# Issuing the experts' second-half weights after the first gathers, and norming the last two heads inside the projection

**Trace summary.** The page is one execution under the profiler, slowest core; times in us unless marked ns, Lnnn a source line. Parts: engine busy times, 40 slices in busy tenths (PEclk is TensorE's granted clock), DMA queues, the critical chain, the costliest instruction groups (busy, mean ns, idle before and its releaser), DMA issues. The chain is left out here.

```text
span 2453.6 us, 26623 instructions
## 1 busy us (share of the span) xinstructions
PE 2096.4 (85%) x10044; PEld 1566.1 (64%) x10044; DVE 1113.7 (45%) x1530; ACT 697.3 (28%) x1021; POOL 319.3 (13%) x299
## 2 busy tenths in 40 slices
PE   5988994878878996899929999997897658999999
PEld 2766762322246774788817888885675436788887
DVE  3433333111135678665483544334487343544333
ACT  2331131111124443112123322222443452422222
POOL 1331011111123430323101000000000110100000
PEclk9998696999989998899969999999998879999999
DMA  8155026999931221000002333331221002333331
GB/s 314 52 184 187 1 69 262 418 424 423 417 142 48 90 86 51 1 1 1 1 17 79 93 103 94 94 99 56 77 77 52 0 0 69 94 95 96 95 100 52
DMA packets 61937, 283.12 MB, mean 115 GB/s; under 512 B 9984, under 2 KB 11296, under 8 KB 52512
## 3 DMA queue, kind: packets, MB, share of 16 engines
q1 hardware_dynamic: 53072, 266.95, 30.9%
q0 software_dynamic: 6256, 11.03, 1.2%
q10 hardware_dynamic: 2528, 4.01, 0.5%
HBM read 280.90 MB, written 14.68 MB: 120 GB/s over the span
## 5 line engine op out<-in xcount | busy, mean ns | idle before, releaser
L307 PE MATMUL ps<-ff_hhi,ff_whi 128*128 128x512 f32 x704 | 276.9, 393 | 8.5 <-DVE ff_hlo L2486 8.3
L2404 DVE TENSOR_TENSOR ff_wlo<-ring,ff_whi 128x1024 fp32r<-128x1024 f32 x132 | 163.4, 1238 | 247.5 <-ACT ff_whi L2400 247.5
L309 PE MATMUL ps<-ff_hlo,ff_whi 128*128 128x512 f32 x704 | 275.4, 391 | 0.0
L308 PE MATMUL ps<-ff_hhi,ff_wlo 128*128 128x512 f32 x704 | 275.4, 391 | 0.0
L2400 ACT ACTIVATE ff_whi<-ring 128x1024 fp32r<-128x1024 f32 x132 | 139.2, 1055 | 321.7 <-PE ps L309 299.9
L1451 PE MATMUL ps<-w_up,hgT 128*64 128x512 f32 x576 | 145.2, 657 | 45.4 <-DMA w_up<-experts 45.4
L307 PEld LDWEIGHTS ps<-ff_hhi,ff_whi 128*128 128x128 f32 x704 | 133.2, 189 | 38.2 <-DVE ff_wlo L2404 10.2
L308 PEld LDWEIGHTS ps<-ff_hhi,ff_wlo 128*128 128x128 f32 x704 | 133.2, 189 | 28.1 <-issue 0.5
L309 PEld LDWEIGHTS ps<-ff_hlo,ff_whi 128*128 128x128 f32 x704 | 133.0, 189 | 27.9
L307 PE MATMUL ps<-ff_ahi,ff_whi 128*128 128x512 f32 x352 | 136.9, 389 | 0.0
L308 PE MATMUL ps<-ff_ahi,ff_wlo 128*128 128x512 f32 x352 | 136.9, 389 | 0.0
(11 more groups left out here) (553 smaller groups left out, 4135.1 us busy)
## 6 DMA issues: line engine op xcount, KB each, us to landing
ring<-stream SPq DMA_DIRECT2D x276, 512.0 KB, 3.6
w_up<-experts SPq DMA_DIRECT2D x36, 2048.0 KB
mix<-experts SPq DMA_DIRECT2D x18, 1024.0 KB, 19.9
hn<-experts SPq DMA_DIRECT2D x18, 1024.0 KB, 21.1
yrow<-y_dram SPq DMA_DIRECT2D x4, 1024.0 KB, 8.0
tab<-table POOLq DMA_DIRECT2D x1, 2528.5 KB, 12.3
res<-xT ACTq DMA_DIRECT2D x1, 2048.0 KB, 18.6
h_dram<-mix SPq DMA_DIRECT2D x4, 512.0 KB, 11.3
```

Of the source, the lines that this page charges most:

```text
L307: pe.matmul(out, w_hi, a_hi, start=start, stop=False)
L308: pe.matmul(out, w_lo, a_hi, start=False, stop=False)
L309: return pe.matmul(out, w_hi, a_lo, start=False, stop=stop)
L2404: ve.tensor_tensor(w_lo[:, j % 2, :], ring[:, (B0 + j) % SLOTS, :], w_hi[:, j % 2, :].bitcast(F32), ALU.subtract).then_inc(blocks_done, 1)
```

**Old kernel.**

- median of 3 runs: 2438.69 us (2437.46 to 2439.86)
- the profiled execution, its own time: 2455.42 us
- its span in the trace: 2453.6 us
- mean granted TensorE clock: 0.921
- PE busy: 2096.4 us (85%)
- DVE busy: 1113.7 us (45%)
- ACT busy: 697.3 us (28%)
- POOL busy: 319.3 us (13%)
- DMA, mean over the span: 115 GB/s

**Computes.**

```python
def hier_moe(h, w_rg, w_re, w_e_in, w_e_out):      # 32 experts, 2 for each token
    t = h.reshape(-1, D)
    pg = jax.nn.softmax((t @ w_rg), axis=-1)
    gp, gi = lax.top_k(pg, 1)
    ...
    def body(acc, inp):
        wi, wo, ge = inp                           # wi 1024 x 512, wo 256 x 1024
        a, u = jnp.split(t @ wi, 2, axis=-1)
        return acc + ((jax.nn.silu(a) * u) @ wo) * ge[:, None], None

def l2_norm(x):
    xf = x.astype(jnp.float32)
    return xf * lax.rsqrt(jnp.sum(xf * xf, axis=-1, keepdims=True) + EPS)

def gdn_mixer(hn, w_in, conv_w, ...):              # 8 heads of 128
    proj = hn @ w_in
    ...
    qkv = jax.nn.silu(causal_depthwise_conv(qkv, conv_w))
    q, k, v = jnp.split(qkv, [GDN_KDIM, 2 * GDN_KDIM], axis=-1)
    q = l2_norm(heads(q, GDN_DK))
    k = l2_norm(heads(k, GDN_DK))
    ...
```

**Patch.** It has four parts. In the routing stage the first `w_down` issues go from behind the stores to the head of the next block's sync queue, behind a wait for both first gathers. In the same stage VectorE counts the extra slots of an expert with one comparison and one reduction where it took seven comparisons, and makes the token list ahead of the expert list. In the output projection that precedes it, VectorE adds a tile to the residual before it splits the weights of the tile two further on. In the last turn of the delta rule's projection the four sums of squares (Q and K of two heads) are taken between the two heads' last tiles, each into its own 32 partitions of one PSUM bank; one root and one reciprocal serve all four, and TensorE sends each group back to all partitions behind the last tile, where VectorE multiplies by it.

```diff
                 sp.wait_ge(h_stored, TT * 16)
-                for s in range(2):
-                    for u in range(2):
-                        sp.dma_start(w_down[s][:, u, :], experts[2 * s + u, :, KT * 512:]).then_inc(down_in[s], 16)
...
                 for n in range(KT):
-                    if n + 2 < KT:
-                        rest_of_block(n + 2)
                     ve.wait_ge(o_used, n + 1)
...
                     if n:
                         keep_turned(n - 1)
+                    if n + 2 < KT:
+                        rest_of_block(n + 2)
...
-                step(ve.tensor_copy(count, ps[:, 5, TT * NEXP:(TT + 1) * NEXP]))
-                step(ve.tensor_scalar(more, count, SLOT + 0.5, None, ALU.is_gt))
-                for m in range(2, T // SLOT):
-                    step(ve.scalar_tensor_tensor(more, count, m * SLOT + 0.5, more, ALU.is_gt, ALU.add))
+                steps = gt_[...]                      # 128 x (32 x 7)
+                step(ve.tensor_scalar(count, ps[:, 5, TT * NEXP:(TT + 1) * NEXP], -0.5, 1.0 / SLOT, ALU.add, ALU.mult))
+                step(ve.tensor_tensor(steps, count.unsqueeze(2).to_broadcast([P, NEXP, T // SLOT - 1]),
+                                      number[:, 1:T // SLOT].unsqueeze(1).to_broadcast([P, NEXP, T // SLOT - 1]),
+                                      ALU.is_ge))
+                step(ve.tensor_reduce(more.unsqueeze(2), steps, AX.X, ALU.add))
...
+                ve.wait_ge(tok_found, 1)              # the five instructions of tok_v and moves, from behind
+                ...                                   # the eight of meta to ahead of them
                 later = number[0:1, 0:MORE]
...
+                for s in range(2):                    # next block, sync queue, ahead of its loop
+                    sp.wait_ge(M["gathered"][s], 16)
+                for s in range(2):
+                    for u in range(2):
+                        sp.dma_start(w_down[s][:, u, :], experts[2 * s + u, :, KT * 512:]).then_inc(down_in[s], 16)
...
# delta rule's projection, final turn; own = rs[:, 0, 0, :]
-                    for u in range(2):
-                        tile(u, 2)
-                        tile(u, 3)
-                turns(pe, one_turn, lambda before: [sums(u, before) for u in range(2)])
+                    tile(0, 2)
+                    tile(0, 3)
+                    if final:
+                        for u in range(2):
+                            for j in range(2):
+                                pe.wait_ge(squared[u], t * 2 + j + 1)
+                                g = 32 * (2 * u + j)
+                                m = pe.matmul(ps[g:g + 32, 0, :], ones[:, 0:32], sq[:, u, j, :], start=True, stop=True)
+                        m.then_inc(own_summed, 1)
+                    tile(1, 2)
+                    tile(1, 3)
+                    if final:
+                        pe.wait_ge(own_inverted, 1)
+                        for g in range(4):
+                            pe.matmul(ps[:, 4 * (g // 2) + g % 2, :], ident[:, 32 * g:32 * g + 1].to_broadcast([P, P]), own,
+                                      start=True, stop=True).then_inc(own_back, 1)
...
+                        if final and u == 0:          # ScalarE, ahead of the first head's gate
+                            act.wait_ge(own_read, 1)
+                            act.activation(own, own, ACT.Sqrt).then_inc(own_rooted, 1)
...
-                    for u in range(2):
-                        convolve(u, 2)
-                turns(ve, one_turn, lambda before: [normalise(u, before) for u in range(2)])
+                    convolve(0, 2)
+                    if final:
+                        ve.wait_ge(own_summed, 1)
+                        ve.tensor_scalar(own, ps[:, 0, :], EPS, None, ALU.add).then_inc(own_read, 1)
+                        ve.wait_ge(own_rooted, 1)
+                        ve.reciprocal(own, own).then_inc(own_inverted, 1)
+                    convolve(1, 2)
+                    if final:
+                        for g in range(4):
+                            ve.wait_ge(own_back, g + 1)
+                            x = head((Q, K)[g % 2], t, g // 2)
+                            ve.scalar_tensor_tensor(x, x, (P ** -0.5, 1.0)[g % 2], ps[:, 4 * (g // 2) + g % 2, :],
+                                                    ALU.mult, ALU.mult).then_inc(own_done, 1)
```

More of the change, by code:

```diff
@@ L1317, in _ @@
                 near, beyond = far[:, 0], far[:, 1]
-                step(ve.tensor_copy(count, ps[:, 5, TT * NEXP:(TT + 1) * NEXP]))
-                step(ve.tensor_scalar(more, count, SLOT + 0.5, None, ALU.is_gt))
-                for m in range(2, T // SLOT):
-                    step(ve.scalar_tensor_tensor(more, count, m * SLOT + 0.5, more, ALU.is_gt, ALU.add))
+                steps = gt_[:, :, :, :].rearrange("p f t e -> p (f t e)")[:, 0:NEXP * (T // SLOT - 1)].rearrange(
+                    "p (e m) -> p e m", e=NEXP)
+                step(ve.tensor_scalar(count, ps[:, 5, TT * NEXP:(TT + 1) * NEXP], -0.5, 1.0 / SLOT, ALU.add, ALU.mult))
[3 more added lines that the diff above has]
+                step(ve.tensor_reduce(more.unsqueeze(2), steps, AX.X, ALU.add))
                 step(ve.tensor_tensor_scan(upto_, ones[:, 0:NEXP], more, 0.0, ALU.mult, ALU.add))
@@ L1347, in _ @@
                                      lane_f[:, c, :].to_broadcast([P, TT, P]), ALU.is_equal).then_inc(lanes_ready, 1)
+                ve.wait_ge(tok_found, 1)
+                step(ve.tensor_scalar(tok_v[:, 0, :], ps[:, 3, 0:PAIRS], NO_TOKEN, None, ALU.add))
+                step(ve.tensor_scalar(tok_v[:, 1, :], tok_v[:, 0, :], T - 0.5, -float(T), ALU.is_ge, ALU.mult))
+                step(ve.tensor_tensor(tok_v[:, 1, :], tok_v[:, 1, :], tok_v[:, 0, :], ALU.add))
+                ve.tensor_copy(moves[:, 0:PAIRS, 0], tok_v[:, 1, :]).then_inc(tok_ready, 1)
+                ve.tensor_copy(moves[:, 0:PAIRS, 1], tok_v[:, 0, :]).then_inc(tok_ready, 1)
                 later = number[0:1, 0:MORE]
@@ L1362, in _ @@
                 step(ve.tensor_copy(meta[:, :], meta_f[:, :]))
[L1363 to L1368, removed]
                 ve.wait_ge(tok_ready, 3)
@@ L1591, in program @@
              "qk_step", "qk_done"))
+        own_summed, own_read, own_rooted, own_inverted, own_back, own_done = (
+            sem(f"g_own_{n}") for n in ("summed", "read", "rooted", "inverted", "back", "done"))
+        own = rs[:, 0, 0, :]
         with nc.Block() as block:
@@ L1598, in _, with turns @@
                 load_blocks(sp, STREAM["gdnout"].start + SLOTS)
-            def turns(eng, one_turn, last):
+            def turns(eng, one_turn):
                 one_turn(0, None, False)
@@ L1604, in turns @@
                 one_turn(HEADS // 2 - 1, HEADS // 2 - 2, True)
-                last(HEADS // 2 - 1)
             def place_of(u, j):
@@ L1710, in one_turn @@
                         turned_gates()
-                    for u in range(2):
-                        tile(u, 2)
-                        tile(u, 3)
-                turns(pe, one_turn, lambda before: [sums(u, before) for u in range(2)])
+                    tile(0, 2)
[14 more added lines that the diff above has]
+                                      start=True, stop=True).then_inc(own_back, 1)
+                turns(pe, one_turn)
             @block.gpsimd
@@ L1834, in one_turn @@
                         silu(u, 2)
-                turns(act, one_turn, lambda before: [roots(u, before) for u in range(2)])
+                turns(act, one_turn)
             @block.vector
@@ L1954, in one_turn @@
                                        ).then_inc(ab_cols, 1)
-                    for u in range(2):
-                        convolve(u, 2)
-                turns(ve, one_turn, lambda before: [normalise(u, before) for u in range(2)])
+                    convolve(0, 2)
[11 more added lines that the diff above has]
+                                                    ALU.mult, ALU.mult).then_inc(own_done, 1)
+                turns(ve, one_turn)
         st.close()
```

**After the run.** Run time went down by 1.1%.

| | before | after |
|---|---|---|
| median of 12 runs each | 2439.97 us (2437.46 to 2456.51) | 2417.0 us (2414.72 to 2432.53) |
| ratio, 95% interval | | 0.9893 (0.9869 to 0.9916) |
| lower group of runs, median | 2439.95 us (11 of 12) | 2416.5 us (10 of 12) |
| the profiled execution | 2455.42 us, span 2453.6 | 2415.56 us, span 2413.4 |
| mean granted TensorE clock | 0.921 | 0.931 |

The change is worth about 23.4 us, 1.0%. The two traces already differ ahead of all that the change touches. These rows are of the stretch from 244 to 293 us, the first of the profile before, the second of the profile after.

A forecast was written before the change was run, and what follows sets the result against it. The prediction took the expert stage to be bound by its weight stream, with slack only at its start. Its terms, 9 + 0.7 + 1 + 12.5 + 3 = 26 us, shaded to 25, gave 2414 us, range 2407 to 2425.

The forecast's parts named there:

- The projection's tail: End of the delta rule's projection: sums move ahead of the last two tiles, root and reciprocal hide; block ends 12.5 us earlier.
- The clock: Block after the delta rule's projection: TensorE no longer idles 17 us, so next products run at full clock; about 3 us.
- The delayed weights: Expert stage start: gathers land at about 405 us, `w_down` fills idle DMA time, the whole weight stream shifts by 9 us.
- The earlier residual add: Output projection: adding a tile to the residual earlier saves about 1 us of TensorE stalls.
- The shorter count of the extra slots: Routing stage: the shorter count saves some 0.7 us of the VectorE chain.
- The way to slower that the forecast named: Expert stage: gathers' 13.6 us is own latency, `w_down` holds up next weights; root, reciprocal delay tiles; about 2445 us; slower 0.03.

**Why the prediction was right.**

The change gains 23.4 us (2439.95 to 2416.5 us, 1.0%; ratio 0.9893, 0.9869 to 0.9916). Its main cause is the shorter tail of the delta rule's projection: 5.2 us of it are left of 21.1, and with this part alone the kernel took 2427.0 us where before took 2440.5. The forecast was 2414 us as a sum of five terms, 26 us shaded to 25. It named the main cause, but that the total came out well is in part luck: two terms were too small by 3 us each, and two too large by 3 us or more each.

**The projection's tail, forecast 12.5 us: the main cause, and larger.** The forecast said that four serial reciprocals of 3.35 us keep VectorE after the last tile, that one root and one reciprocal hide behind the last tiles, and that four products of 0.94 us and one multiply remain. The tail, from the end of the last tile to the next block's first product, shrank by 16.0 us, 0.4 of them given back by the longer projection. Grouping and hiding share it: with the grouped sums, root and reciprocal placed behind the last tile the tail is 13.9 us and the kernel is 6.5 us slower than the changed one. The term that was mis-sized is the sums of squares, charged at the 3.6 us that they took before. In the changed kernel each product writes 32 partitions, and the eight instructions take 1.07 us in all.

By the Trainium skill, "TensorEngine Tiling (Array Packing)", section "Tiling Modes", a 128-row array splits into four column tiles of 32 that work in parallel; the trace agrees, with 1.07 us for four groups where four full-width sums took 3.60.

**The clock, forecast 3 us: not there in the end.** The forecast was that TensorE, no longer idle for 17 us, would run the next block at full clock. That block's first 12.4 us were granted 0.59 where 0.50 had been, a gain of 1.9 us. But a later stretch of the same block, with the same 368 products, was granted 0.91 where 0.97 had been and took 3.2 us more. From the block's first product to the end it is 1483.4 us after and 1482.5 us before. This is not a fixed price of the new norms: in a trace of the changed kernel without the added wait, whose norms are the same, it is 1481.1 us, and with the old norms the 368 products took 52.1 us at 0.97 twice and 53.5 us at 0.94 once. So the term is worth between 1 us lost and 1.4 us gained in the traces at hand. Why the low stretches fall where they do is open.

**The delayed weights (`w_down` issued at the head of the expert stage), forecast 9 us: about 6.** The forecast said that the gathers stood behind 4.2 MB of `w_down`, that they would land at about 405 us, 3.6 us after an issue at 401.4, and that the weight stream, which bounds the stage, would shift by what TensorE gains. The mechanism holds: the gathers land 6.4 us after issue where the second took 11.8, and from the first gather to the next `w_up` issue it is 21.4 us where it was 27.0. With this part alone the kernel took 2434.6 us where before took 2440.5. Two things were left out. Bytes of the sync queue still move beside the gathers, 1.16 MB of the earlier `w_up` from 380.6 to 388.6 us, so they land after 6.4 us and not 3.6; a later gather in the profile before, beside which the sync queue moved nothing, took 4.0 us. And TensorE needs the first gather alone, but starts 0.4 us after the landing of the second, which is issued 1.4 us later: 414.6 and 415.0 us before, 388.3 and 388.7 us after. What holds it is GpSimd's DRAIN at the end of the routing block, 13.0 us long before and 7.5 us after, which ends 0.1 to 0.2 us behind the second landing in each of the seven traces. The added wait of the sync queue is idle for the same reason: without it `w_down` went out at the same place, 1.2 us after TensorE's first turn, and the kernel took 2417.4 us where the changed one takes 2416.5. So what frees the gathers here is that the issue stands in the next block. What was moved now stands ahead of the next pair of gathers, which take 9.8 us to land and not 4.0, at no cost here: they have landed by 404.3 us and their rows are first turned at 413.1 us.

By the Trainium skill, "DMA: Bandwidth & Descriptors", section "Queues, rings and completion order", the engines take turns between queues packet by packet, and the write that counts a transfer as done comes only after every earlier write of that DMA engine, from all its queues. The landing times agree with the second: 4.0 us with nothing of the sync queue beside the gather, 6.4 beside the end of `w_up`, 11.8 behind `w_down`.

**The earlier residual add, forecast 1 us: 3 to 4.** The forecast gave no working for it. Six of the eight tiles lost 0.7 us each: in the middle of a tile TensorE waited 0.48 us for rows that ScalarE scales from the residual, and VectorE's weight split of 1.2 us stood ahead of the add. With the order alone tiles follow at 7.11 us where they took 7.81 to 7.84, the stage is 4.1 us shorter, and the kernel took 2437.4 us where before took 2440.5.

**The shorter count of the extra slots, forecast 0.7 us: 0.8.** From the last router product to the first gather it is 25.17 us after and 25.95 before. This part was not run alone.

**The sum.** The parts run alone gain 5.9, 3.1 and 13.5 us, and the count 0.8: 23.3 us, against 23.4 measured. That this fits to 0.1 us is chance, since the runs behind one of these medians are four to six and spread over 3.5 to 8.5 us. Over all runs alike the two smaller parts do not show (ratios 0.9997, 0.9969 to 1.0025, for the weights, and 0.9992, 0.9966 to 1.0018, for the residual order), because more of those kernels' runs were of the upper group; these two gains rest on medians within a group and on the stretches of the traces. By stretches of the two traces, from the output projection on, the change gains 24.9 us: 4.6 in the output projection, 0.8 by the count, 5.6 from the first gather to the next `w_up`, 16.0 in the tail, less 0.8 in the rest of the expert stage, 0.4 in the delta rule's projection and 0.9 behind it. The way to slower that the forecast named, gathers whose 13.6 us are their own latency, is refuted by 6.4 us. And the profile before is of a run whose TensorE clock stood at 0.60 instead of 0.93 for 49 us ahead of everything that changed; compared by their spans alone the two traces would show a gain of 40.2 us, of which 15.3 belong to that.

**What to carry to other kernels.**

Serial work behind the last tile is worth nearly its full length: 16.0 us less of it made this kernel 13.5 us faster. Here 7.2 us were saved by doing it once for several items in partition groups, and 8.8 us by starting it while tiles remain. A transfer that the next stage waits for should be issued with nothing large in flight beside it: what is needed later can follow it at no cost if the DMA engines would idle anyway, as the 4.2 MB of `w_down` did here. A transfer that GpSimd has issued can hold all engines at the end of a block of code, those too that don't need it, so look for its DRAIN there. Where an engine works in a fixed order, ask of each instruction ahead of a short chain to TensorE whether it could stand behind it; a wait of half a microsecond in each tile is easily passed over in a busy share (TensorE was busy for 47.1 of the 50 us from 320 us before, and for all 50 with the residual order alone), but it stands out in the distance from tile to tile.

**What the runs showed of the hardware that was not expected.**

- Four products into 32 partitions each, of 128x512 float32, took 1.07 us together, where four into 128 partitions took 3.60 us.
- A gather's time from issue to landing depends on what moves beside it on another queue: 4.0 us with nothing of the sync queue beside it, 6.4 us beside 1.16 MB (the end of `w_up`), 11.8 us beside 4.92 MB (the rest of `w_up`, then `w_down`).
- All engines entered the block behind the gathers 0.4 us after the second had landed, in all seven traces, though TensorE's own instructions wait there for the first gather only. GpSimd's DRAIN at the end of the block took 13.0 us before and 7.5 us after and ended 0.1 to 0.2 us behind that landing.
- The granted clock can take back a gain some 50 us later: the same 368 products took 52.07 us at 0.97, 53.49 to 53.66 us at 0.94 and 55.29 to 55.30 us at 0.91 in seven traces. Kernels with the same norms had different values: 52.07 and 53.49 us with the old ones, 53.64 and 55.30 us with the new. What decides between them is open.
